# Alternating the two heads of a job, product by product, in the recurrence's outputs and scores

**Trace summary.** How to read it: one execution, slowest core, us unless ns; L and a number is a source line. 1 busy time by engine, 2 the same in 40 slices (tenths; PEclk the granted TensorE clock), 3 DMA queues, 4 the chain that set the end, 5 groups by cost and what they waited for, 6 DMA issues and landing times.

```text
span 3085.8 us, 37544 instructions; the slowest of 8 cores (3073.6 to 3085.8 us)
## 1 busy us (share of the span) xinstructions
PE 2441.1 (79%) x12408; PEld 1125.9 (36%) x12408; DVE 1488.4 (48%) x1750; ACT 829.0 (27%) x1371; POOL 554.5 (18%) x623
## 2 busy tenths in 40 slices
PE   1577688343999989999987767927199997999997
PEld 0243334121444434444434333402044443444443
DVE  0376567476555542221245664846755554122225
ACT  0555422301222231001134553240022223110113
POOL 2433201000112231001133330100111113100103
PEclk9865599586999999999998658958599999999998
DMA  9200228001686425325331003800156331621603
GB/s 200 30 6 6 33 35 102 0 0 19 90 127 62 48 27 60 28 29 58 55 98 18 6 6 42 96 0 1 10 68 116 34 35 16 70 28 19 67 8 110
DMA packets 267466, 143.67 MB, mean 47 GB/s; under 512 B 193680, under 2 KB 253840, under 8 KB 266256
## 3 DMA queue, kind: packets, MB, share of 16 engines
q0 software_dynamic: 241648, 95.80, 29.4%
q1 hardware_dynamic: 25632, 45.47, 5.0%
HBM read 218.15 MB, written 18.87 MB: 77 GB/s over the span
## 4 chain that ended last, share of the span: by engine, by line
PE 71%; DVE 12%; ACT 7%; issue 6%; DMA 2%; DVEq 0%; POOL 0%; ACTq 0%; POOLq 0%; SPq 0%
PE ps L322 42%; PE ps L1666 10%; PE ps L1530 3%; PE ps L1505 3%; DMA arena<-ada_w 2%; PE ps L1158 2%; PE ps L1159 2%; PE ps L1160 2%; PE ps L491 2%; DVE arena L536 2%; PE ps L783 2%; PE ps L762 1%; DVE arena L1462 1%; DVE arena L1369 1%; PE ps L779 1%
## 5 line engine op out<-in xcount | busy, mean ns | idle before, releaser
L322 PE MATMUL ps<-h,arena 128*128 128x512 bf16 x6144 | 1442.5, 392 | 150.7 <-ACT arena L1417 57.7
L322 PEld LDWEIGHTS ps<-h,arena 128*128 128x128 bf16 x6144 | 606.8, 100 | 925.5 <-issue 267.4
L1695 DVE TENSOR_TENSOR arena<-ps,arena 128x512 bf16<-128x512 f32 x176 | 121.7, 692 | 486.3 <-PE ps L322 481.5
L1666 PE MATMUL ps<-arena 128*128 128x512 bf16 x1408 | 305.5, 379 | 3.8 <-DVE arena L1695 3.8
L1682 ACT ACTIVATE arena<-ps 128x512 f32<-128x512 f32 x176 | 105.1, 598 | 650.5 <-PE ps L322 650.5
L1547 ACT ACTIVATE arena<-ps 128x512 f32<-128x512 f32 x256 | 153.1, 598 | 400.1 <-PE ps L322 386.2
L1563 DVE TENSOR_TENSOR arena<-ps,arena 128x512 f32<-128x512 f32 x192 | 132.8, 692 | 201.5 <-ACT arena L1547 199.9
L310 POOL DMA_DIRECT2D arena<-ffn_w x100 | 90.3, 912 | 672.0 <-PE ps L322 600.0
L1666 PEld LDWEIGHTS ps<-arena 128*128 128x128 bf16 x1408 | 137.5, 98 | 170.8 <-issue 5.6
L1505 PE MATMUL ps<-arena 128*128 128x512 bf16 x384 | 115.5, 383 | 97.4 <-DMA arena<-pool_w 96.5
L1704 DVE SCALAR_TENSOR_TENSOR arena<-ps,mod,arena 128x512 f32<-128x512 f32 x128 | 95.0, 749 | 195.0 <-PE ps L1666 195.0
(11 more groups left out here) (150 smaller groups left out, 2476.3 us busy)
## 6 DMA issues: line engine op xcount, KB each, us to landing
arena<-ada_w POOLq DMA_DIRECT2D x24, 1024.0 KB, 10.8
arena<-ffn_w POOLq DMA_DIRECT2D x88, 256.0 KB, 6.0
arena<-w_in POOLq DMA_DIRECT2D x72, 256.0 KB, 11.1
arena<-xT SPq DMA_DIRECT2D x64, 256.0 KB, 11.7
arena<-ffn_w POOLq DMA_DIRECT2D x8, 1056.0 KB, 14.2
xs<-arena SPq DMA_DIRECT2D x4, 2048.0 KB, 7.0
arena<-xs SPq DMA_DIRECT2D x4, 2048.0 KB, 8.9
yT<-arena SPq DMA_DIRECT2D x32, 256.0 KB, 3.4
```

The costliest lines, as they stand in the source:

```text
L322: inst = pe.matmul(ps[bank][:], lhsT=wt[:, off(kc):off(kc) + 128], rhs=h[:, kc, gsl(g)], start=(kc == 0), stop=(kc == KC - 1))
L1666: inst = pe.matmul(ps[i % 4][:], lhsT=wF2[:, c:c + 128], rhs=ff_a[:, jj, gsl(g)], start=(jj == 0), stop=(jj == 10))
```

**Old kernel.**

- median of 3 runs: 3086.62 us (3083.07 to 3087.32)
- profiled execution: 3087.44 us
- its span on the slowest core: 3085.8 us (all cores 3073.6 to 3085.8)
- PE busy: 2441.1 us, 79%
- PE weight loads (PEld) busy: 1125.9 us, 36%
- DVE / ACT / GpSimd (POOL) busy: 1488.4 / 829.0 / 554.5 us
- PE products at L783: 93.7 us, x1024
- PE products at L779: 77.1 us, x256
- PE products at L748: 17.4 us, x256
- granted PE clock, 300 to 400 us: 0.56 of full speed

**Computes.**

```python
qc, lf, vc = chunks(q), chunks(logf), chunks(v)          # (B, H, n, 32, 64)
kc = -jnp.expm1(lf)
bcum = jnp.cumsum(lf, axis=3)
decay = jnp.exp(jnp.where(mask[:, :, None], bcum[..., :, None, :] - bcum[..., None, :, :], -jnp.inf))
scores = jnp.einsum("bhntk,bhntsk,bhnsk->bhnts", qc, decay, kc)
o_intra = jnp.einsum("bhnts,bhnsv->bhntv", scores, vc)
chunk_kv = jnp.einsum("bhnsk,bhnsv->bhnkv", kc * jnp.exp(blast - bcum), vc)
# scan over the chunks: S <- chunk_decay * S + chunk_kv, s_starts holds S before each chunk
o_inter = jnp.einsum("bhntk,nbhkv->bhntv", qc * jnp.exp(bcum), s_starts)
o = o_intra + o_inter
```

**Modification.** In the scores the loop over the four blocks of 128 tokens goes outside the loop over the two heads, so that the heads alternate; each head's semaphore is still raised by its own last product. In the outputs both heads' products with the values come first, and then the four chunk products of each head, alternating. The products, their operands and their number stay as they were, and so do all waits.

```diff
@@ hgrn_scores
-        for hh in range(2):
-            hp = slice(64 * hh, 64 * hh + 64)
-            for ti in range(4):
+        for ti in range(4):
+            for hh in range(2):
+                hp = slice(64 * hh, 64 * hh + 64)
                 tsl = slice(ti * 128, (ti + 1) * 128)
                 inst = pe.matmul(ps[2 + hh][:, tsl], lhsT=hb_kp[J % 2][hp, tsl], rhs=hb_qp[J % 3][hp, tsl], start=True, stop=True)
-            inst.then_inc(*psum_full.mark("sc", l, J, hh))
+                if ti == 3:
+                    inst.then_inc(*psum_full.mark("sc", l, J, hh))
@@ hgrn_outputs
                 hp = slice(64 * hh, 64 * hh + 64)
                 pe.matmul(ps[6][hp, tsl], lhsT=hb_v[:, g * 4 + ti, p * 128 + hh * 64:p * 128 + hh * 64 + 64],
                           rhs=hb_PT[J % 2][:, hh, tsl], start=True, stop=False)
-                for j in range(4):
-                    csl = slice(ti * 128 + j * 32, ti * 128 + j * 32 + 32)
+            for j in range(4):
+                csl = slice(ti * 128 + j * 32, ti * 128 + j * 32 + 32)
+                for hh in range(2):
+                    hp = slice(64 * hh, 64 * hh + 64)
                     inst = pe.matmul(ps[6][hp, csl], lhsT=hb_Sb[unit(J, i) % 4][hp, (ti % 2) * 4 + j, :],
                                      rhs=hb_qp[J % 3][hp, csl], start=False, stop=(j == 3))
         inst.then_inc(*psum_full.mark("o", l, J))
```

**Effect.** Run time stayed within half a per cent, down by 0.38%.

The changed kernel takes 3074.2 us (median), the one before 3087.0 us in the same comparison: a ratio of 0.9962, 95% interval 0.9946 to 0.9978, or about 12 us less. Medians are of all runs; ratios leave out runs in a slower state, in which the cores of one die show a lower clock. The forecast was 3066 us, 21 us less, in a range of 3046 to 3086 us.

What follows compares the result with a forecast made beforehand. Forward jobs were taken as bound by waits through PE's state products and outputs, then ACT's copy and conversion. 24 us saved on the path less 3 us gives 3086.6 - 21 = 3065.6, about 3066 us; 8 in 10 between 3046 and 3086.

Steps and rivals of the forecast that it cites:

- That the heads overlap: Outputs on PE: one head's chunk product loads weights or runs during the other head's; 0.055 us instead of 0.08 each.
- The saving in a job: Outputs of a job: 0.8 us from 32 chunk products plus 0.1 us for each of four value-product pairs, 1.2 us.
- The path: Recurrence: outputs on the path in 16 forward and 4 backward jobs, (16 + 4) x 1.2 = 24 us.
- The scores: Scores on PE: nothing gained, as eight products already take 0.62 us together and so overlap before the change.
- head 0's later semaphore: Scores: head 0's semaphore rises about three starts, 0.15 us, later; 20 x 0.15 = 3 us lost.
- The stated risk: Outputs: each head change costs like a tile change, chunk product 0.13 us not 0.08; 32 us, about 3119 us; slower 0.08.

**Why the prediction was right in direction and too high in size.**

Main cause of the outcome: both heads' chunk products (32 columns, 64 rows of the array each) now run side by side, because the value product of the second head (128 columns, all 128 rows), which stood between them, was moved ahead of both. This halves a job's outputs from 4.24 to 2.21 us, but only 12 of the 32 jobs have their outputs on the path, which is worth 19 us, and 9 us of that were given back as a lower clock in early steps whose PE had become emptier.

A layer has 16 jobs; the step of a job is the time from its first state product to that of the next job, and all step times here are means of the eight cores.

- **That the heads overlap** was right; the reason, that alternating product by product lets them, was not. With the value product moved and the chunk products left head by head, and the scores as they were, a job's outputs took 2.27 us and the recurrence's steps together 427.9 us, with the whole change 2.21 and 427.7 us. PE started the chunk products of the two heads side by side in either order; before the change it did not, and there a value product came after every four chunk products. That this product blocks by its use of all rows, and not by its other shape, was not tested: moving it removes both.
- The Trainium skill, "TensorE: Matmul & The Clock Gate", Part 3 (The mechanism), has it that weights are loaded ahead of running products when the row groups do not conflict, so that products in different row groups overlap. The trace agrees: eight chunk products in 0.39 us, where four of one head took 0.39 us.
- **The saving in a job** was forecast at 1.2 us (0.055 us for a chunk product and 0.1 us for a pair of value products); it was 2.03 us. In a steady group of the changed kernel both heads need 0.57 us, what one needed before, so the products of the two heads overlap fully, the value products too.
- **The path** was counted too long: 16 forward jobs and 4 backward ones, because ACT or DVE waited for the outputs there. The 4 backward ones, the last two of each layer, were right; both are in the last step, which gained 3.6 us in each layer, 1.8 us an output where 1.2 were forecast. Of the 16 forward jobs only jobs 8 to 11 of each layer were on the path (steps 9 to 12): 12.0 us, or 1.5 us each, less than the 2.2 us that their outputs lost, as something else then set the pace, in steps 11 and 12 the turn over DVE's products, the transposes, the scores and DVE's scan and mask. Jobs 0 to 3 gained nothing. In the first layer before the change ACT had waited 22.0 us for the outputs of jobs 0 to 3 and 23.2 us for those of jobs 8 to 11: a wait that a trace shows is not yet a wait of the path.
- **Not in the sum at all** was the clock, the largest part of the miss. In steps 2, 3, 7 and 8 of a layer PE waits for ACT ahead of a projection block; with shorter outputs this wait grew (0.9 to 3.5 us in step 7), the granted clock was 0.57 in the block where it had been 0.81, and its eight products took 3.25 instead of 2.26 us. These four steps lost 9.1 us in both layers together. With idle products put into the waits alone the block ran at the full clock in 1.89 us, these steps gave back 10.4 us, and the changed kernel fell from 3074.2 to 3067.6 us; with the new order of the outputs in jobs 8 to 15 alone, so that PE stayed about as full as before in the early jobs, the time was 3070.0 us.
- **How far the gain could go** is shown by leaving the chunk products out: another 51 us of outputs less, 6.1 us less in the recurrence's steps, and 3073.7 us. Steps 11 and 12 stayed at 9.7 to 10.1 us; they are bound by the turn over DVE.
- **The scores** were rightly held for nothing: the eight took 0.62 us before and 0.61 us after. In the trace before the change the heads' score products already started in turns although the program had them head by head. The 3 us that were set down for head 0's later semaphore had no ground: already before the change the product that raises it was the seventh of the eight to start, and it still is. With the scores and the order of the chunk products put back together the recurrence took 0.2 us more, not less.
- **The stated risk**, that each change of head costs a change of tile, did not come about: the eight alternating chunk products take 0.39 us.

That the time came so near the forecast is in part luck, as errors cancelled: 24 us were set down as 20 outputs at 1.2 us, and 19.2 us were gained by 12 outputs at 1.6 us; 3 us set down for the semaphore were not lost, but 9.1 us that were not foreseen were lost by the clock. The sum of 19.2 us gained, 9.1 lost and 1.7 gained elsewhere is 11.8 us; 12 us were measured.

**What to carry to other kernels.**

Here products in different row halves overlapped by themselves (a job's outputs took 2.27 us head by head, 2.21 us alternating); what to look for is a product of another shape that uses all rows and stands between them, and to move it, before the small ones are interleaved by hand. Before a saving is multiplied by the number of jobs, look which jobs' steps the engine really sets: a wait that shows beside it is not proof, and a run without the work altogether is a quick bound. A less busy PE was slower here where it mattered (0.57 of full speed for 0.81): check the granted clock of the next long product before and after.

**What the runs showed of the hardware that was not expected.**

- PE did not start small products in program order where they lay in different row halves. In the scores of all 32 jobs, on every core, before the change the two products that raise the heads' semaphores, fourth and eighth in the program, are the seventh and eighth to start. With four chunk products of head 0 ahead of four of head 1 in the program, the records show pairs 13 ns apart.
- Within one head, chunk products of 32 columns start 53 to 75 ns apart at the lower clock, while value products of the two heads, of 128 columns each, in different column halves, start 3 to 4 ns apart after the change, but for the first two of a job.
- Eight useless products of 512 columns (1.89 us) in a wait made the next eight products 1.4 us shorter (1.89 instead of 3.25 us), at a granted clock of 1.00 instead of 0.57.
